# A width-4 depthwise causal convolution on TensorE with diagonal weight matrices

**Profile.** The page is one execution under the profiler, slowest core; times in us unless marked ns, Lnnn a source line. Parts: engine busy times, 40 slices in busy tenths (PEclk is TensorE's granted clock), DMA queues, the critical chain, the costliest instruction groups (busy, mean ns, idle before and its releaser), DMA issues. The chain is left out here.

```text
span 11130.7 us, 125938 instructions; the slowest of 8 cores (11047.2 to 11130.7 us)
## 1 busy us (share of the span) xinstructions
PE 8614.8 (77%) x34752; PEld 3604.0 (32%) x34752; DVE 3728.0 (33%) x4834; ACT 4745.4 (43%) x8517; POOL 966.4 (9%) x1741
## 2 busy tenths in 40 slices
PE   6777898889888855799997977844333699996776
PEld 2332333333333322244443433311111244443333
DVE  3332212221222166122321332347776232322222
ACT  2335787778777733122221212246665122221111
POOL 2221000000000000011110001210000111110000
PEclk8888888889888877789998988876666899998778
DMA  4331000000000066311215554433332412114332
GB/s 129 119 116 41 12 3 12 12 12 7 9 12 4 3 176 186 82 55 57 68 45 143 175 148 147 151 122 107 113 114 91 103 58 68 59 55 132 103 102 82
DMA packets 422267, 899.45 MB, mean 81 GB/s; under 512 B 34832, under 2 KB 156560, under 8 KB 420496
## 3 DMA queue, kind: packets, MB, share of 16 engines
q1 hardware_dynamic: 268960, 472.22, 14.5%
q0 software_dynamic: 152656, 419.17, 12.1%
HBM read 568.92 MB, written 370.72 MB: 84 GB/s over the span
## 5 line engine op out<-in xcount | busy, mean ns | idle before, releaser
L514 ACT ACTIVATE sb_Pb<-ps_sbk 128x512 bf16<-128x512 f32 (+3 forms) x4352 | 2179.3, 577 | 277.0 <-PE ps_sbk L512 221.5
L526 PE MATMUL ps_ob<-sb_Pb,sb_vres 128*65 128x512 bf16 (+3 forms) x4352 | 1773.4, 408 | 59.4 <-DVE sb_Pb L516 44.5
L512 PE MATMUL ps_sbk<-sb_Qs,sb_Ks 70*128 70x512 bf16 (+3 forms) x4352 | 1768.1, 407 | 41.2 <-DMA sb_Qs<-qaug 38.1
L735 PE MATMUL ps_pg<-sb_hT,sb_wg 128*128 128x512 bf16 x5632 | 1376.0, 389 | 149.3 <-DMA sb_wu<-ffn_w_up 149.3
L789 PE MATMUL ps_po<-sb_aT,sb_wd 128*128 128x512 bf16 x5632 | 1295.8, 388 | 123.1 <-DMA sb_wd<-ffn_w_down 123.1
L737 PE MATMUL ps_pu<-sb_hT,sb_wu 128*128 128x512 bf16 x5632 | 1375.0, 388 | 0.0
L739 ACT ACTIVATE sb_sg<-ps_pg 128x512 f32<-128x512 f32 x704 | 420.3, 597 | 1945.2 <-PE ps_pg L735 1739.7
L740 DVE TENSOR_TENSOR sb_ast<-sb_sg,ps_pu 128x512 bf16<-128x512 f32 x704 | 481.1, 687 | 2015.9 <-PE ps_pu L737 1845.7
L526 PEld LDWEIGHTS ps_ob<-sb_Pb,sb_vres 128*65 128x65 bf16 x4352 | 514.8, 118 | 1322.9 <-issue 1302.4
L576 ACT ACTIVATE sb_m<-ps_po 128x512 f32<-128x512 f32 x512 | 305.7, 597 | 1466.1 <-PE ps_po L789 890.8
L312 DVE RECIPROCAL sb_rstd<-sb_rstd 128x512 f32<-128x512 f32 x128 | 428.8, 3350 | 1498.1 <-ACT sb_rstd L311 1498.1
(11 more groups left out here) (128 smaller groups left out, 6857.4 us busy)
## 6 DMA issues: line engine op xcount, KB each, us to landing
sb_xT<-res SPq DMA_DIRECT2D x112, 2048.0 KB, 11.6
res<-sb_xT POOLq DMA_DIRECT2D x64, 2048.0 KB, 9.5
actT<-sb_ast POOLq DMA_DIRECT2D x704, 128.0 KB, 2.0
sb_aT<-actT SPq DMA_DIRECT2D x32, 2816.0 KB, 14.2
sb_xr<-xrT SPq DMA_DIRECT2D x16, 2060.0 KB, 15.7
sb_xin<-x SPq DMA_DIRECT2D x16, 2048.0 KB, 13.1
gT<-sb_og POOLq DMA_DIRECT2D x128, 256.0 KB, 2.5
xrT<-sb_og POOLq DMA_DIRECT2D x128, 256.0 KB, 3.7
```

What stands on the lines that cost most here:

```text
L512: fw.group([lambda e: e.matmul(sbk[b][:, c0:TT], lhsT=Ks[s][:, kb * 128:(kb + 1) * 128], rhs=Qs[s][:, qi * TT + c0:(qi + 1) * TT], start=T ...
L514: fw.do(act, lambda e: e.activation(out=Pb[b][:, c0:TT], in_=sbk[b][:, c0:TT], func=AF.Exp), rd=[sbkt[b]], wr=[Pbt[b]])
L526: tok = fw.group([lambda e: e.matmul(ob[o][0:DH + 1, c0:TT], lhsT=vres[:, kb, h, 0:DH + 1], rhs=Pb[b][:, c0:TT], start=(kb == 0), stop=(kb ...
L735: fns = [(lambda e, k=k: e.matmul(pg[b][:], lhsT=wg[:, k, c * 128:(c + 1) * 128], rhs=hT[s][:, k, :], start=(k == 0), stop=(k == KC - 1))) ...
```

**Old kernel.**

- Time, median of 2 runs: 11072.94 us (11021.13 to 11124.75)
- Time of the profiled execution: 11132.32 us
- Its span, slowest core: 11130.7 us
- Busy TensorE / VectorE / ScalarE / GpSimd: 77% / 33% / 43% / 9%
- Stretch 7365 to 8620 us (phase7): TensorE busy 465.07 us, VectorE 932.76 us, ScalarE 830.00 us
- Granted TensorE clock in that stretch: 0.67 of full speed

**Computes.**

```python
def causal_depthwise_conv(x, conv_w, conv_b):      # conv_w: (4, C)
    y = lax.conv_general_dilated(
        x, conv_w[:, None, :], window_strides=(1,), padding=[(CONV_WIDTH - 1, 0)],
        dimension_numbers=('NWC', 'WIO', 'NWC'), feature_group_count=C)
    return y + conv_b

def odd_mixer(h, w_in, conv_w, conv_b, w_a, b_a, w_x, b_x, lam, w_out):
    proj = h @ w_in
    gate, xr = jnp.split(proj, 2, axis=-1)
    xr = causal_depthwise_conv(xr, conv_w, conv_b)
    y = rg_lru(xr, w_a, b_a, w_x, b_x, lam)        # h_t = a_t h_{t-1} + sqrt(1-a_t^2) (i_t x_t)
    return (jax.nn.gelu(gate) * y) @ w_out
```

**Change tried.** The four taps become four matmuls that accumulate in one PSUM bank, with fp32 128x128 matrices that hold the tap's weights on their diagonal and fp32 input shifted by the tap. The matrices are built once on VectorE, 32 steps over the identity. ScalarE reads the bank twice, adding the bias, for the fp32 and the bf16 result. The projection's banks go from three to two, to free one for the convolution. All of the next tile's convolution stands ahead of the present tile's projection in program order.

```diff
--- before.py
+++ after.py
@@ -916,7 +916,13 @@
                 tail = Tail(fw, st, "7", V_POST + 8)
                 pa = [ps_in(st, f"pa{i}") for i in range(2)]; pat = [T() for _ in range(2)]
                 px = [ps_in(st, f"px{i}") for i in range(2)]; pxt = [T() for _ in range(2)]
-                po = [ps_in(st, f"po7{i}") for i in range(3)]; pot = [T() for _ in range(3)]
+                po = [ps_in(st, f"po7{i}") for i in range(2)]; pot = [T() for _ in range(2)]
+                pc = ps_in(st, "pc7"); pct = T()
+                dg = sb_in(st, "dg", [128, 4 * KC, 128], F32); dgt = T()
+                for j in range(4):
+                    for c in range(KC):
+                        fw.do(dve, lambda e, j=j, c=c: e.tensor_scalar(out=dg[:, j * KC + c, :], in0=ident[:], scalar1=vcol(V_CW + 8 * j, c), scalar2=None, op0=ALU.mult), wr=[dgt])
+                dgt.const = True
                 cnt = {"po": 0, "g": 0, "b": 0}
 
                 def load_xr(i):
@@ -928,24 +934,14 @@
                 def load_x(i):
                     fw.dma(sp, xT[0][:], res_d[:, :, i * TT:(i + 1) * TT].rearrange("k p t -> p k t"), "ldx0", wr=xTt[0])
 
-                def conv_a(i):
-                    xc, xct = xc2[i % 2], xct2[i % 2]
-                    for c in range(KC):
-                        fw.do(act, lambda e, c=c: e.activation(out=xc[:, c, :], in_=xr[0][:, c, 0:TT], func=AF.Identity, scale=vcol(V_CW, c), bias=vcol(V_CB, c)),
-                              rd=[xrt[0]], wr=[xct[c]])
-
-                def conv_b(i):
-                    xc, xct = xc2[i % 2], xct2[i % 2]
-                    for c in range(KC):
-                        for j in range(1, 4):
-                            fw.do(dve, lambda e, c=c, j=j: e.scalar_tensor_tensor(out=xc[:, c, :], in0=xr[0][:, c, j:j + TT], scalar=vcol(V_CW + 8 * j, c), in1=xc[:, c, :], op0=ALU.mult, op1=ALU.add),
-                                  rd=[xrt[0]], wr=[xct[c]])
-
-                def conv_c(i):
+                def conv_pe(i):
                     xc, xct = xc2[i % 2], xct2[i % 2]
                     xcb, xcbt = xcb2[i % 2], xcbt2[i % 2]
                     for c in range(KC):
-                        fw.do(act, lambda e, c=c: e.activation(out=xcb[:, c, :], in_=xc[:, c, :], func=AF.Copy), rd=[xct[c]], wr=[xcbt[c]])
+                        fns = [(lambda e, j=j, c=c: e.matmul(pc[:], lhsT=dg[:, j * KC + c, :], rhs=xr[0][:, c, j:j + TT], start=(j == 0), stop=(j == 3))) for j in range(4)]
+                        fw.group(fns, rd=[xrt[0], dgt], wr=[pct])
+                        fw.do(act, lambda e, c=c: e.activation(out=xc[:, c, :], in_=pc[:], func=AF.Identity, bias=vcol(V_CB, c), scale=1.0), rd=[pct], wr=[xct[c]])
+                        fw.do(act, lambda e, c=c: e.activation(out=xcb[:, c, :], in_=pc[:], func=AF.Identity, bias=vcol(V_CB, c), scale=1.0), rd=[pct], wr=[xcbt[c]])
                         if debug:
                             fw.dma(sp, dbg["xc"][c, :, i * TT:(i + 1) * TT], xc[:, c, :], "dbg0", rd=[xct[c]])
 
@@ -993,7 +989,7 @@
 
                 def outproj(i):
                     for c in range(KC):
-                        b = cnt["po"] % 3
+                        b = cnt["po"] % 2
                         cnt["po"] += 1
                         fns = [(lambda e, k=k, c=c, b=b: e.matmul(po[b][:], lhsT=w_out[:, k, c * 128:(c + 1) * 128], rhs=zT[:, k, :], start=(k == 0), stop=(k == KC - 1))) for k in range(KC)]
                         fw.group(fns, rd=zTt, wr=[pot[b]], extra=wtoks)
@@ -1006,20 +1002,15 @@
                 load_xr(0)
                 load_g(0)
                 load_x(0)
-                conv_a(0)
-                conv_b(0)
-                conv_c(0)
+                conv_pe(0)
                 for i in range(NT):
                     if i + 1 < NT:
                         load_xr(i + 1)
                     recur(i)
                     if i + 1 < NT:
-                        conv_a(i + 1)
-                        conv_b(i + 1)
+                        conv_pe(i + 1)
                         load_g(i + 1)
                     outproj(i)
-                    if i + 1 < NT:
-                        conv_c(i + 1)
                     outfin(i)
                     if i + 1 < NT:
                         load_x(i + 1)
```

**Effect.** Run time went up by 3.6%.

| | before | after |
|---|---|---|
| Time, median | 11110.3 us (10 runs) | 11542.56 us (11 runs) |
| Ratio, with 95% interval | | 1.0361 (1.0301 to 1.0422) |
| Span of the profiled execution, slowest core | 11130.7 us | 11425.9 us |
| Recurrent phase: TensorE / VectorE / ScalarE busy | 465 / 933 / 830 us in 1255 us | 914 / 653 / 835 us in 1635 us |
| Granted TensorE clock there | 0.67 | 0.82 |

A forecast was written before the change was run, and what follows sets the result against it. No engine's total was taken as the bound, but each tile's chain of waits in the recurrent phase. Net +24.5 us per tile, 367 over 15 tiles, plus about 20: 11073 + 390 = 11463; predicted 11465 us, range 11340 to 11720.

The forecast's parts named there:

- Where the change acts: Recurrent phase, about 7364 to 8615 us: sixteen tiles of some 77 us, each a chain, TensorE idle more than half.
- The price of a channel: Convolution on TensorE: four fp32 matmuls, 3.45 us, plus two evictions of 0.6 and handovers that cannot overlap: about 4.9 us.
- The whole convolution: Eight channels on TensorE ahead of the projection: 39 us, or 43 with the first matmuls at the low clock.
- Its start: Convolution cannot start before xr lands, 25 us after the tail, because the load still queues behind the store.
- The loss at the projection's start: Output projection starts 68 us after the tail instead of 37: a loss of 31 us per tile.
- The gain behind it: Projection start to reciprocal: casts before the reciprocal go, some 18 us instead of 25, a gain of about 6.5.
- Together: Recurrent phase: net +24.5 us per tile, 367 for 15 tiles, the first convolution about 20 more.
- The way to no loss: Convolution fits wholly into TensorE's idle time before the projection: only 6.5 us per tile count, about 10970; same 0.04, faster 0.01.

**Why the prediction was right.**

The main cause of the measured loss: 32 fp32 matmuls per tile, run channel by channel through one bank, lie on the chain of waits that sets every tile's length. With these matmuls alone left out, the recurrent phase took 1214.8 us in place of 1652.8 (before: 1263.3) and the kernel 0.9924 times the time of before (0.9863 to 0.9985); the work that left VectorE and ScalarE saves 48.5 us, and the matmuls cost 438.

- **Where the change acts, right.** The forecast put all of the loss into the recurrent phase and reckoned 390 us. The phase grew by 389.5 us on one core, by 372 to 396 on the other three that hold data, so the agreement to a microsecond is chance. The time grew by 3.61% (3.01 to 4.22), to 11542.56 us for the forecast 11465; some 37 us of that distance lie in the time of before, 11110.3 us over ten runs against the 11073 from which the forecast started.
- **The price of a channel, a little low.** It was put at 4.9 us: four fp32 matmuls, 3.45 us, plus a handover. It measured 5.18. The matmuls were right: three banks, which let ScalarE read beside them, brought 3.43 us a channel. The handover was mis-sized, 1.75 us instead of about 1.45. Most of the difference is the end of the last matmul: from the first start to the last end the four take 3.67 us, and with a single bank the 0.24 beyond their pace overlap nothing. ScalarE's two reads took 1.26 us end to end, close to the 1.2 assumed, and 0.25 us passed between the engines, as assumed. The whole convolution took 42.2 us in the tile read, and 43 were forecast, in part by misses that cancel: 2.3 us were lost to the low clock in the first channel (5.92 us of matmuls instead of 3.67) where about 4 were allowed, and the last channel's handover, which the forecast counted, holds nothing up.
- **Its start, right, for a reason that is not the only one.** It was said that it cannot begin before the input lands, 25 us after the tail (the VectorE steps that end a tile: normalise, add the residual): 23.7 in one tile, 26.0 in the next. Yet with the input load queued earlier the phase shrank by 72.5 us only: ScalarE empties the bank just after its square roots, and TensorE waited 13.76 us for that.
- **The loss at the projection's start, right.** Forecast 68 us after the tail instead of 37; measured 66.0 in one tile and 68.9 in the next, instead of 37.5.
- **The gain behind it, right in size, partly by chance.** From the projection's start to the tail's reciprocal on VectorE 18 us instead of 25 were forecast, a gain of 6.5; measured 17.6 instead of 23.2 and 24.1 in two tiles of before, a gain of 5.6 to 6.6. The forecast laid it all on the ScalarE casts that go. From the projection's third chunk on, where the clock is high in all, the stretch to the reciprocal took 17.5 us before, 14.1 after, and 14.1 with the matmuls left out: the casts gave 3.4 us. The other 2 to 3 us come from the clock, which the forecast did not reckon with here: the convolution's matmuls run just ahead, so the projection starts at the high clock, and its third chunk comes 3.45 us after its start, where before it took 5.7 to 6.6.
- **Together, right.** The forecast was 24.5 us more for each of fifteen tiles and about 20 for the first convolution, which nothing hides. The tile read grew from 76.0 to 98.8 us (28.5 lost, 5.6 won) and the next to 101.7; the mean over core 0 grew from 76.0 to 100.6, by 24.7. The start of the phase up to its first tail grew by 45.0 us; it holds one more convolution of that kind, so some 20 are left for the first.
- **The way to no loss did not open.** It would have needed the convolution to fit into TensorE's idle time ahead of the projection. That time, 29 us of waiting per tile, is real, but the input and ScalarE are both late in it. Nor is there room behind the projection: with the convolution moved there the phase took 1833.9 us, another 181.1, since the next gates need its result.

TensorE's price for fp32 is seen by the records alone: two records of 0.43 us each for a matmul of 512 columns, against 0.216 for a bf16 one (nine in 1.94 us in the projection, eight of its own and one that adds up squares). The Trainium skill, "TensorE: Matmul & The Clock Gate", section "Back-to-back issue gap", gives N / 2.4 + 2.5 ns as the isolated gap from one matmul to the next at the high clock, 216 ns for 512 columns, and about 131 ns in a sustained stream. The bf16 records agree with the first figure, no run here shows the second, and the fp32 matmuls need four times the first.

**What to carry to other kernels.**

An engine's idle time counts for moved work only between the moment when its input is there and its output is needed, and only if the engine that takes the output away is free then too; look at that window in one tile before the busy shares. Work that runs channel by channel through a single PSUM bank pays fill plus drain for each; with three banks the drain was hidden, which gave back about half of what the matmuls cost here (206 of 438 us). Price an fp32 matmul by its own records: here four times a bf16 one of the same shape.

**What the runs showed of the hardware.**

- **TensorE's clock.** With 1.51 us of idle time after every 3.67 us of matmuls it stayed at the high level (2.4 GHz) once reached, and so it did with 1.51 after every 1.96 us (two of the four matmuls left out). After an idle time of 15.29 us the first matmuls ran at the low one (1.2 GHz): 5.92 us for that channel's eight records, 3.67 for a later one's. The phase's mean granted clock rose from 0.67 to 0.82 of full speed.
- **fp32 weights load slower.** A 128x128 fp32 load took 189 ns, a bf16 one 98 (medians); in the three-bank run none of that showed beside the matmuls. The Trainium skill, "TensorE: Matmul & The Clock Gate", section "Weight-path perf modes — Fast Weight Load (FWL) and DoubleRow", says that the fast load is not for fp32; these records agree.
- **ScalarE.** A read of a full bank (128x512 fp32) took 0.69 us with a bias column (Identity) and 0.60 without (Copy).
